# A hybrid encoder layer on eight cores: weight pieces, square sums, a shared normalisation and a later mask buffer

## The chip, the cores and the metric

The kernel runs on one Trainium2 chip, as one program on all 8 NeuronCores. Each core has five engines with an instruction queue each: TensorE (PE in the rows, with its weight loads as PEld), VectorE (DVE), ScalarE (ACT), GpSimd (POOL) and SyncE (SP), which here only issues DMAs. The metric is the device time of the slowest core in microseconds (us).

## What is computed

One layer over 512 new frames and, on the last core, 64 frames of a running stream. All values are float32.

```python
h   = x @ w_in    # RG-LRU x | RG-LRU gate | band q,k,v | FoX q,k,v | FoX forget logits
y_A = RG-LRU(causal depthwise conv4(x branch)) * gelu(gate)        # 8 blocks of 128 channels
y_B = chunk-band attention with a learned relative bias            # 4 heads
y_C = forgetting attention, bias from cumulated log forget values  # 4 heads
x   = LN1(alpha * x + concat(rms(y_A), rms(y_B), rms(y_C)) @ w_out)
x   = LN2(alpha * x + relu(x @ w_up)^2 @ w_down)
```

`D_MODEL` is 2048, the hidden width 8192, a head has 128 channels.

## The kernel before

Each core owns 74 rows (`T`) and projects a window of 512 frames (`W`), which its attention and its recurrence need. No core waits for another one. Every float32 operand of a big product is split into a high part (`w_hi`, `x_hi`, a ScalarE copy to fp32r) and a low part (`w_lo`, `x_lo`, VectorE: raw minus high), and each product runs as three passes: high by high, low by high, high by low.

**Weights.** The weights are a list of 184 units of 128 x 2048 elements (1 MB): 40 of `w_in` (x branch, gate, band, fox), 16 of `w_out`, 64 of `w_up`, 64 of `w_down`. `RING` is the order in which they and the context (`x_ctx`, transposed) are loaded by SyncE. Each entry goes to a raw buffer; from the last four units of `w_in` on there are 19 such buffers (6 `raw`, 5 `raw_x`, 2 `raw_rows`, `raw_y`, `raw_keys`, 3 `raw_r`, `raw_mask`), many of which lie over tensors that have served their purpose. `_slots()` plans with fixed costs which buffer an entry takes; SyncE walks through `RING` in that order and waits, ahead of each issue, until the buffer's last content has been split (`lo_done`, L421) or, the first time that a borrowed buffer is used, until the tensors under it are dead: `raw_mask` waits for `f_bias` and `k_out` (L426), `raw_r` for the last attention product (L429). `hi(n)` (L460) and `lo(n)` (L735) split entry n; three buffers `w_hi`/`w_lo` stand between them and TensorE.

**Stages.** Unit 0 of the x branch comes in four parts between nine pieces of the context (L1203), along with the forget logits (L1213). Then x units and gate units (L1228) take turns, while ScalarE, GpSimd and VectorE do the convolution (`conv`, L758 to L762) and the recurrence of one block (`lru_1`, `lru_2`; GpSimd L1121 and L1123). `c_sp` and `half_b` are small constants of the recurrence, made from `lambda_steps`. After them come band v (L1254 to L1256) and q, fox v and q, the keys, and attention head by head between the products. `square_sum` (L1261) multiplies the squares of y with a matrix of ones to get the sum over channels for the root mean square. The output projection (L1441) adds up in four banks of PSUM; LN1 takes statistics there (L974), normalises in four quarters on VectorE (`centred`, L985), transposes on TensorE (L1467) and splits again (L672, L990). Then `w_up` (L1497) and `w_down` (L1441) run, and LN2 with gain and shift ends the program (L1027 to L1039, L716, L719, L1188, L1190), with eight stores of the output by SyncE (L437). `keep_clock` issues products of the identity that nobody reads.

The forget values take a way through DRAM: TensorE, ScalarE, GpSimd's queue, back as `logf_window`; VectorE joins them to `logf_rows` (L850 to L852, signals `f_joined`) behind `lru_2` of block 6. ScalarE waits for `f_joined` before it copies the gate rows out of PSUM (L542), and TensorE waits for that copy (`g_rows`) before the first band q unit (L1228).

## Time and profile before

| | |
|---|---|
| three timed runs | 823.73 us median (823.11 to 824.56) |
| the profiled execution | 822.75 us |
| its span on the slowest core (core 5) | 821.2 us |
| spans of the other cores | 809.1 to 818.7 us |
| bytes moved by core 5's DMA engines | 207.32 MB, 252 GB/s over the span |

The span runs from the first to the last instruction of a core; some 1.6 us of the execution's time lie around it. Times in rows count from the start of the span of core 5. A matmul's duration overlaps with the next one's, so the distance of two starts is what one costs.

### The profile page before, as it was taken

What the parts mean: (1) busy time and instruction counts of PE and PEld (TensorE: products, weight loads), DVE (VectorE), ACT (ScalarE), POOL (GpSimd) and SP (SyncE); (2) the same over time, 40 slices, a digit from 0 to 9 for tenths busy, and PEclk for the clock granted to TensorE, in tenths of its full rate; (3) what the DMA queues carried; (4) which work ended last, traced back from release to release, by engine and by line L of the source; (5) the groups of instructions that cost most, each with busy time, mean ns of one, the idle gap of its engine ahead of it and who ended that gap; (6) DMA issues with size and microseconds to landing.
All of it is one profiled execution on the core that took longest, in us unless ns stands there. A gap on an engine that the chain in (4) does not pass through costs nothing.

```text
span 821.2 us, 10181 instructions; the slowest of 8 cores (809.1 to 821.2 us)
## 1 busy us (share of the span) xinstructions
PE 784.9 (96%) x3592; PEld 542.7 (66%) x3592; DVE 564.5 (69%) x482; ACT 490.6 (60%) x445; POOL 95.2 (12%) x87
## 2 busy tenths in 40 slices
PE   3999999899999999999998999999999999999994
PEld 2577777677788777886665666666666666555662
DVE  2677887864413554247878888888887888777786
ACT  3567877673311542237666777777776776665772
POOL 1013224121100110303412000000000000000001
PEclk9999999999999999999999999999999999999998
DMA  8983244447633335577699999999999999999972
GB/s 211 322 294 128 105 158 158 147 155 255 224 122 111 127 130 189 217 248 235 210 324 330 339 337 324 335 334 342 336 319 338 342 342 326 336 343 340 328 258 81
DMA packets 32993, 207.32 MB, mean 252 GB/s; under 512 B 4512, under 2 KB 4612, under 8 KB 9648
## 3 DMA queue, kind: packets, MB, share of 16 engines
q1 hardware_dynamic: 30352, 198.83, 72.6%
q0 software_dynamic: 2592, 7.84, 3.1%
q8 instruction: 29, 0.48, 0.2%
q14 instruction: 20, 0.16, 0.1%
HBM read 205.39 MB, written 1.26 MB: 252 GB/s over the span
## 4 chain that ended last, share of the span: by engine, by line
PE 69%; DMA 9%; DVE 7%; ACT 6%; issue 3%; POOL 3%; SPq 1%; DVEq 0%; ACTq 0%; POOLq 0%
PE psum L1497 22%; PE psum L1441 17%; PE psum L1203 7%; DMA raw_y<-in_w_down 6%; PE psum L1383 6%; PE psum L1256 3%; PE psum L1255 3%; PE psum L1254 3%; PE psum L1228 3%; DMA raw<-in_w_in 2%; DVE w_lo L735 2%; POOL t L1123 2%; POOL t L1121 2%; ACT w_hi L460 1%; SPq L431 1%
## 5 line engine op out<-in xcount | busy, mean ns | idle before, releaser
L735 DVE TENSOR_TENSOR w_lo<-raw,w_hi 128x2048 fp32r<-128x2048 f32 (+1 forms) x122 | 263.0, 2161 | 117.4 <-ACT w_hi L460 116.6
L460 ACT ACTIVATE w_hi<-raw 128x2048 fp32r<-128x2048 f32 (+1 forms) x124 | 221.3, 1790 | 126.0 <-PE psum L1256 42.3
L1441 PE MATMUL psum<-w_hi,h_parts 128*74 128x512 f32 x488 | 125.4, 394 | 3.3 <-DVE w_lo L735 3.1
L1441 PEld LDWEIGHTS psum<-w_hi,h_parts 128*74 128x74 f32 x488 | 68.4, 143 | 48.7 <-issue 8.9
L1203 PE MATMUL psum<-x_hi,w_hi 128*128 128x512 f32 x192 | 78.0, 406 | 14.6 <-DVE x_lo L735 12.6
L1497 PE MATMUL psum<-w_hi,x_hi 128*74 128x512 f32 x256 | 80.7, 397 | 0.7 <-DVE x_lo L990 0.7
L1497 PE MATMUL psum<-w_hi,x_lo 128*74 128x512 f32 x256 | 80.1, 394 | 0.0
L1497 PE MATMUL psum<-w_lo,x_hi 128*74 128x512 f32 x256 | 80.1, 394 | 0.0
L1203 PE MATMUL psum<-x_hi,w_lo 128*128 128x512 f32 x192 | 77.0, 401 | 0.0
L1203 PE MATMUL psum<-x_lo,w_hi 128*128 128x512 f32 x192 | 77.0, 401 | 0.0
L735 DVE TENSOR_TENSOR w_lo<-raw_x,w_hi 128x2048 fp32r<-128x2048 f32 (+1 forms) x29 | 63.1, 2180 | 13.4 <-ACT w_hi L460 13.3
L1441 PE MATMUL psum<-w_lo,h_parts 128*74 128x512 f32 x244 | 66.2, 393 | 0.0
L460 ACT ACTIVATE w_hi<-raw_x 128x2048 fp32r<-128x2048 f32 (+1 forms) x29 | 53.0, 1827 | 18.6 <-PE psum L1497 10.2
L1203 PEld LDWEIGHTS psum<-x_hi,w_hi 128*128 128x128 f32 x192 | 36.6, 191 | 27.2 <-issue 17.6
L1497 PEld LDWEIGHTS psum<-w_lo,x_hi 128*74 128x74 f32 x256 | 36.9, 144 | 22.6 <-issue 0.7
L1497 PEld LDWEIGHTS psum<-w_hi,x_lo 128*74 128x74 f32 x256 | 36.7, 143 | 22.6 <-issue 0.4
L1497 PEld LDWEIGHTS psum<-w_hi,x_hi 128*74 128x74 f32 x256 | 36.3, 145 | 22.0 <-issue 1.2
L1256 PE MATMUL psum<-w_hi,x_lo 128*128 128x512 f32 x128 | 50.8, 397 | 0.0
L1255 PE MATMUL psum<-w_lo,x_hi 128*128 128x512 f32 x128 | 50.8, 397 | 0.0
L1254 PE MATMUL psum<-w_hi,x_hi 128*128 128x512 f32 x128 | 50.6, 395 | 0.2 <-issue 0.2
L1441 PEld LDWEIGHTS psum<-w_lo,h_parts 128*74 128x74 f32 x244 | 34.9, 143 | 21.5
L735 DVE TENSOR_TENSOR w_lo<-raw_r,w_hi 128x2048 fp32r<-128x2048 f32 x17 | 38.9, 2292 | 10.0 <-ACT w_hi L460 10.0
(262 smaller groups left out, 1151.7 us busy)
## 6 DMA issues: line engine op xcount, KB each, us to landing
raw<-in_w_in SPq DMA_DIRECT2D x39, 1024.0 KB, 5.7
raw<-in_w_down SPq DMA_DIRECT2D x36, 1024.0 KB, 23.6
raw<-in_w_up SPq DMA_DIRECT2D x28, 1024.0 KB, 16.3
raw_x<-in_w_up SPq DMA_DIRECT2D x15, 1024.0 KB, 17.0
raw_r<-in_w_up SPq DMA_DIRECT2D x11, 1024.0 KB, 16.7
raw<-in_w_out SPq DMA_DIRECT2D x9, 1024.0 KB, 7.8
raw_x<-in_w_down SPq DMA_DIRECT2D x7, 1024.0 KB, 23.2
raw_y<-in_w_down SPq DMA_DIRECT2D x6, 1024.0 KB, 23.6
```

The lines of the kernel that those rows point to most:

```text
L460: act.activation(WH[i % NW][:, a:b], raw, ACT.Copy).then_inc(hi_done, 1)
L735: dve.tensor_tensor(low, raw, high.bitcast(F32), ALU.subtract).then_inc(lo_done, 1)
L1121: pool.tensor_tensor(T1[:, :], T1[:, :], KEEP[:, :], ALU.mult).then_inc(t_kept, 1)
L1123: pool.tensor_tensor(T1[:, :], T1[:, :], FIRST[:, :], ALU.add).then_inc(t1_done, 1)
L1203: mm = pe.matmul(PS[:, bank, :], w, x[:, k, :], start=(k + p == 0), stop=(k == KT - 1 and p == 2))
L1228: mm = pe.matmul(PS[0:T, bank, :], x, w[:, at:at + 512], start=(k + p == 0), stop=(k == KT - 1 and p == 2))
L1254: pe.matmul(PS[:, bank, :], XH[:, k, tok], a, start=(k == 0), stop=False)
L1255: pe.matmul(PS[:, bank, :], XH[:, k, tok], b, start=False, stop=False)
L1256: mm = pe.matmul(PS[:, bank, :], XL[:, k, tok], a, start=False, stop=(k == KT - 1))
L1383: mm = pe.matmul(PS[:, h, :], w, x[:, k, :], start=(k + p == 0), stop=(k == KT - 1 and p == 2))
L1441: mm = pe.matmul(PS[0:T, 4 + c, :], x, w[:, 512 * c:512 * c + 512], start=False, stop=False)
L1497: mm = pe.matmul(PS[0:T, bank + c, :], x[:, k, :], w[:, at:at + 512], start=(k + p == 0), stop=(k == KT - 1 and p == 2))
```

## The change

It has nine parts, which the diff below shows at their core (the names of new semaphores and the transposed blocks' waits are left out of it).

1. `RING`: unit 0 begins with 128 of its columns, the last context piece is cut in two, and unit 1 comes in four parts of 512 columns, each with its own waits in `project_t`.
2. ScalarE and VectorE do `conv(0)` ahead of the split of the gates' weights, the constants and the split of unit 2; VectorE does unit 3's split before block 1's convolution too. GpSimd issues the loads `keep`, `first` and `logf_cached` only after the context piece of k = 8 has been copied.
3. `keep_clock(6, 16)` runs on TensorE ahead of everything, and the one before LN1 has 10 products instead of 8.
4. The three instructions on `logf_rows` stand ahead of `lru_2` of block 6.
5. Square sums: for y_A and y_B VectorE adds over the 8 or 4 tiles (`add_squares`), and one product with the ones follows. For y_C three products come ahead of output unit 10 and the fourth after that unit's first pass; the squares are taken from PSUM, ahead of the copy; a Sqrt of ScalarE is issued after the last copy of probabilities.
6. `FOX_LAST_MASK` is 6 instead of 4: the plan hands out `raw_mask` two units later.
7. LN1: quarters 1 and 3 are normalised on ScalarE, 0 and 2 on VectorE, which also takes the first block after the transposes. The low part of `w_up` unit 1 is made half by GpSimd and half by VectorE.
8. LN2: times gain stays in PSUM, times the deviation plus shift reads it there; the last quarter has one ScalarE instruction less.
9. The stores of rows 64 to 73 are issued by ScalarE.

```diff
-for _j, _parts in enumerate(((1, 1, 2), (2, 2), (2, 2), (2, 2))):
-    RING.append(("w", 0, 512 * _j, 512 * _j + 512))
+for _j, _parts in enumerate(((1, 1, 2), (2, 2), (2, 2), (2, 1, 1))):
+    RING.append(("w", 0, 512 * _j, 512 * _j + (512 if _j else 128)))
     _at = 4 * W * _j
     for _n in _parts:
         RING.append(("context", 0, _at, _at + W * _n))
         _at += W * _n
+        if _at == W:
+            RING.append(("w", 0, 128, 512))
 N_PARTS = 3
 for _u in range(1, N_U - N_PARTS):
-    RING.append(("w", _u, 0, CW))
+    for _c in range(4 if _u == 1 else 1):
+        RING.append(("w", _u, 512 * _c, 512 * _c + 512 if _u == 1 else CW))
     if _u in (1, U["gate", 4]):
         RING.append(("gates", 0 if _u == 1 else 1, 0, CW // 2))
 for _u in range(N_U - N_PARTS, N_U):
     for _c in range(4):
         RING.append(("w", _u, 512 * _c, 512 * _c + 512))
 PLACE = {c[:2]: n for n, c in enumerate(RING)}
+X1_FIRST = RING.index(("w", 1, 0, 512))
...
-FOX_LAST_MASK = 4
+FOX_LAST_MASK = 6
...
-                    for rows in (slice(0, 64), slice(64, T)):
-                        sp.dma_start(io["o_y"][rows, 512 * c:512 * c + 512], XO[rows, 512 * c:512 * c + 512]).then_inc(y_out, 16)
+                    sp.dma_start(io["o_y"][0:64, 512 * c:512 * c + 512], XO[0:64, 512 * c:512 * c + 512]).then_inc(y_out, 16)
...
-                hi(PLACE["w", 1])
-                hi(PLACE["gates", 0])
-                hi(PLACE["w", 2])
...
+                        hi(PLACE["gates", 0])
+                        act.wait_ge(vec_in, 16)
+                        chain(act.activation(LZ[:, 0, :], VEC[:, V_LAM:V_LAM + NA], ACT.Abs))
+                        act.activation(LZ[:, 0, :], LZ[:, 0, :], ACT.Exp, scale=-1.0).then_inc(l_exp, 1)
...
+                    if i == 0:
+                        act.wait_ge(l_u, 1)
+                        act.activation(LZ[:, 2, :], LZ[:, 1, :], ACT.Ln).then_inc(l_ln, 1)
+                        hi(PLACE["w", 2])
+                        next_hi(U["x", 0])
+                    else:
...
-                    act.activation(YF[:, NA + h, :], PS[:, heads_bank(h) + 3, 0:T], ACT.Copy).then_inc(yv, 1)
                     if h == NH:
                         act.wait_ge(ss, 2)
-                    act.wait_ge(yv, h + 1)
-                    act.activation(SQ[:, h % NH, :], YF[:, NA + h, :], ACT.Square).then_inc(sqd, 1)
+                    act.activation(SQ[:, h % NH, :], PS[:, heads_bank(h) + 3, 0:T], ACT.Square).then_inc(sqd, 1)
+                    act.activation(YF[:, NA + h, :], PS[:, heads_bank(h) + 3, 0:T], ACT.Copy).then_inc(yv, 1)
...
+                        else:
+                            act.activation(RSTD[:, 0:1], eps[0:T, :], ACT.Sqrt)
...
+                def row_shift(n):
+                    act.wait_ge(neg_mean, n + 1)
+                    act.wait_ge(rstd_done, n + 1)
+                    chain(act.activation(RSTD[:, 0:1], MV[:, 2:3], ACT.Copy, scale=RSTD[:, 1:2]))
                 row_sd(0)
                 act.wait_ge(k_out, 16 * 2 * NH)
+                row_shift(0)
+                for c in (1, 3):
+                    act.activation(XO[:, 512 * c:512 * c + 512], PS[0:T, 4 + c, :], ACT.Identity, bias=RSTD[:, 0:1], scale=RSTD[:, 1:2]).then_inc(xn_a, 1)
...
+                row_shift(1)
                 at = XO[:, 3 * 512:]
-                act.activation(at, PS[0:T, 7, :], ACT.Identity, bias=MV[:, 2:3]).then_inc(y_c, 1)
-                act.wait_ge(y_g, 1)
-                act.wait_ge(rstd_done, 2)
-                act.activation(at, at, ACT.Copy, scale=RSTD[:, 1:2]).then_inc(y_r, 1)
+                act.activation(at, PS[0:T, 7, :], ACT.Identity, bias=RSTD[:, 0:1], scale=RSTD[:, 1:2]).then_inc(y_c, 1)
+                for c in range(4):
+                    act.wait_ge(*((y_row, c + 1) if c < 3 else (y_last, 1)))
+                    act.dma_start(io["o_y"][64:T, 512 * c:512 * c + 512], XO[64:T, 512 * c:512 * c + 512]).then_inc(y_out, 16)
...
+                def add_squares(n, src):
+                    dve.wait_ge(*((sqa, 1) if n == 0 else (sqd, NH * n)))
+                    dve.tensor_reduce(SD[:, :], src[:, :, :].rearrange("p k c -> p c k"), AX.X, ALU.add).then_inc(sq_added, 1)
...
+                conv(0)
+                lo(PLACE["gates", 0])
...
+                lo(PLACE["w", 2])
+                next_lo(U["x", 0])
+                for i in range(1, NA):
...
+                        if i == NA - 1:
+                            dve.wait_ge(fr_in, 16)
+                            dve.tensor_copy(LOWN[:, :], LFR[:, O0:W])
+                            dve.tensor_tensor(LFC[:, 0:S0], LFC[:, 0:S0], LFR[:, 0:S0], ALU.add)
+                            dve.tensor_tensor(LFC[:, W:NK], LFC[:, W:NK], LFR[:, S0:W], ALU.add).then_inc(f_joined, 1)
                         lru_2(i - 1)
...
+                add_squares(0, SQA)
...
-                for c in range(4):
-                    centred(c)
+                centred(0)
+                centred(2)
+                x1_odd(0)
                 x1_lo(0)
                 x1_odd(1)
                 x1_lo(1)
-                dve.wait_ge(lo_done, ready("w", U_UP + 1))
+                u = U_UP + 1
+                dve.wait_ge(hi_done, ready("w", u))
+                dve.wait_ge(lo_done, ready("w", U_UP))
+                dve.wait_ge(up_half, 1)
+                dve.tensor_tensor(WL[u % NW][:, CW // 2:CW], raw_of(PLACE["w", u])[0][:, CW // 2:CW], WH[u % NW][:, CW // 2:CW].bitcast(F32), ALU.subtract).then_inc(lo_done, 1)
...
-                    return dve.scalar_tensor_tensor(at, PS[0:T, 4 + c, :], MV[:, 0:1], GR[:, part], ALU.subtract, ALU.mult)
+                    return dve.scalar_tensor_tensor(PS[0:T, 4 + c, :], PS[0:T, 4 + c, :], MV[:, 0:1], GR[:, part], ALU.subtract, ALU.mult).then_inc(y_gained, 1)
                 def y_shift(c):
                     at, part = y_parts(c)
-                    dve.scalar_tensor_tensor(at, at, RSTD[:, 1:2], BR[:, part], ALU.mult, ALU.add).then_inc(y_row, 1)
+                    dve.wait_ge(y_gained, c + 1)
+                    dve.scalar_tensor_tensor(at, PS[0:T, 4 + c, :], RSTD[:, 1:2], BR[:, part], ALU.mult, ALU.add).then_inc(y_row, 1)
                 y_gain(0)
+                row_rstd(1)
                 y_gain(1)
-                chain(y_gain(2))
-                row_rstd(1)
-                for c in range(3):
-                    y_shift(c)
+                y_shift(0)
+                y_gain(2)
+                y_shift(1)
+                y_shift(2)
...
+                pool.wait_ge(hi_done, X_PLACE[8] + 1)
                 pool.dma_start(KEEP[:, :], io["keep"]).then_inc(lru_in, 16)
                 pool.dma_start(FIRST[:, :], io["first"]).then_inc(lru_in, 16)
                 pool.dma_start(LFC[:, :], io["logf_cached"]).then_inc(z_par_in, 16)
...
+                        elif u == 1 and k % 4 == 0:
+                            pe.wait_ge(lo_done, X1_FIRST + k // 4 + 1)
...
-                def square_sum(src, count, bank):
-                    for k in range(count):
-                        mm = pe.matmul(PS[:, bank, 0:T], ones[:, :], src[:, k, :], start=(k == 0), stop=(k == count - 1))
-                    mm.then_inc(ss, 1)
+                def square_sum(n, bank):
+                    pe.wait_ge(sq_added, n + 1)
+                    pe.matmul(PS[:, bank, 0:T], ones[:, :], SD[:, :], start=True, stop=True).then_inc(ss, 1)
...
+                keep_clock(6, 16)
...
+                def last_fox_squares():
+                    pe.wait_ge(sqd, 2 * NH)
+                    pe.matmul(PS[:, 1, 0:T], ones[:, :], SQ[:, NH - 1, :], start=False, stop=True).then_inc(ss, 1)
...
+                    if k == N_FOX:
+                        pe.wait_ge(sqd, 2 * NH - 1)
+                        for h in range(NH - 1):
+                            pe.matmul(PS[:, 1, 0:T], ones[:, :], SQ[:, h, :], start=(h == 0), stop=False)
+                    row_products(U_O + k, YH[:, k, :], YL[:, k, :], last_fox_squares if k == N_FOX else None)
...
-                keep_clock(3, 8)
+                keep_clock(3, 10)
```

ScalarE's queue at the start, from the copy of unit 1's high part on. In the names, a number behind `w_hi` or `raw` is that of the buffer. Before:

```order
L460 ACTIVATE w_hi1<-raw4 128x2048 [waits raw_in4]
L456 ACTIVATE w_gates_hi<-raw5 128x1024 [waits raw_in5]
L460 ACTIVATE w_hi2<-raw0 128x2048 [waits raw_in0]
L507 ACTIVATE lambda_steps<-vectors 128x8 [waits vec_in]
L508 ACTIVATE lambda_steps<-lambda_steps 128x8 [waits act_chain]
L510 ACTIVATE lambda_steps<-lambda_steps 128x8 [waits lambda_u]
L517 ACTIVATE conv_in<-psum 128x512 [waits const_done,unit_done]
L521 ACTIVATE z_rows<-psum 8x512 [waits z_done,w_forget_lo]
```

and of the change:

```order
L466 ACTIVATE w_hi1<-raw5 128x512 [waits raw_in5]
L466 ACTIVATE w_hi1<-raw0 128x512 [waits raw_in0]
L466 ACTIVATE w_hi1<-raw1 128x512 [waits raw_in1]
L466 ACTIVATE w_hi1<-raw2 128x512 [waits raw_in2]
L517 ACTIVATE conv_in<-psum 128x512 [waits const_done,unit_done]
L521 ACTIVATE z_rows<-psum 8x512 [waits z_done,w_forget_lo]
L462 ACTIVATE w_gates_hi<-raw3 128x1024 [waits raw_in3]
L524 ACTIVATE lambda_steps<-vectors 128x8 [waits vec_in]
L525 ACTIVATE lambda_steps<-lambda_steps 128x8 [waits act_chain]
L532 ACTIVATE conv_hi<-conv0 128x512 [waits conv_done]
L535 ACTIVATE lambda_steps<-lambda_steps 128x8 [waits lambda_u]
L466 ACTIVATE w_hi2<-raw4 128x2048 [waits raw_in4]
```

The copies of the gates' weights and of unit 2 (`w_hi2`) have moved behind the copy of the first projection out of PSUM, and unit 1 is four copies.

VectorE's queue at the end of the recurrence of block 6. Before, from the split of a weight unit on:

```order
L735 TENSOR_TENSOR w_lo2<-raw4,w_hi2 128x2048 [waits hi_done]
L776 TENSOR_TENSOR u<-u,t1 128x512 [waits factor_done]
L778 SCALAR_TENSOR_TENSOR u<-a,vectors,u 128x1 [waits dve_chain]
L779 SCALAR_TENSOR_TENSOR r<-a,u 128x512 [waits dve_chain]
L780 COPY lru_out<-r 128x1 [waits dve_chain]
L781 COPY y<-r 128x74
L850 COPY logf_own<-logf_window 4x74 [waits logf_rows_in]
L851 TENSOR_TENSOR logf_rows<-logf_rows,logf_window 4x448
L852 TENSOR_TENSOR logf_rows<-logf_rows,logf_window 4x64
L735 TENSOR_TENSOR w_lo0<-raw5,w_hi0 128x2048 [waits hi_done]
L735 TENSOR_TENSOR w_lo1<-raw0,w_hi1 128x2048 [waits hi_done]
```

and of the change:

```order
L760 TENSOR_TENSOR w_lo2<-raw2,w_hi2 128x2048 [waits hi_done]
L866 COPY logf_own<-logf_window 4x74 [waits logf_rows_in]
L867 TENSOR_TENSOR logf_rows<-logf_rows,logf_window 4x448
L868 TENSOR_TENSOR logf_rows<-logf_rows,logf_window 4x64
L801 TENSOR_TENSOR u<-u,t1 128x512 [waits factor_done]
L803 SCALAR_TENSOR_TENSOR u<-a,vectors,u 128x1 [waits dve_chain]
L804 SCALAR_TENSOR_TENSOR r<-a,u 128x512 [waits dve_chain]
L805 COPY lru_out<-r 128x1 [waits dve_chain]
L806 COPY y<-r 128x74
L760 TENSOR_TENSOR w_lo0<-raw3,w_hi0 128x2048 [waits hi_done]
L760 TENSOR_TENSOR w_lo1<-raw4,w_hi1 128x2048 [waits hi_done]
```

The three instructions on `logf` stand ahead of the wait for `factor_done` (GpSimd's L1123) and of the scan (`r<-a,u`).

SyncE's queue from the first unit of `w_up` on. Before:

```order
L431 DMA raw0<-in_w_up 128x2048
L431 DMA raw1<-in_w_up 128x2048
L431 DMA raw_mask<-in_w_up 128x2048
L431 DMA raw_x1<-in_w_up 128x2048
L431 DMA raw2<-in_w_up 128x2048
L431 DMA raw_x2<-in_w_up 128x2048
L431 DMA raw3<-in_w_up 128x2048
L431 DMA raw_r2<-in_w_up 128x2048
```

and of the change:

```order
L438 DMA raw4<-in_w_up 128x2048
L438 DMA raw5<-in_w_up 128x2048
L438 DMA raw_x1<-in_w_up 128x2048
L438 DMA raw0<-in_w_up 128x2048
L438 DMA raw_mask<-in_w_up 128x2048
L438 DMA raw_x2<-in_w_up 128x2048
L438 DMA raw1<-in_w_up 128x2048
L438 DMA raw_r2<-in_w_up 128x2048
```

`raw_mask`, which waits for `f_bias`, holds unit 4 of `w_up` instead of unit 2. Units 2 and 3 take buffers that come free with `lo_done`.

## Rows read from the trace of the kernel before

**Rows 1.** The page: the span, and the busy share of the DMA engines in its 40 slices

```profile
span 821.2 us, 10181 instructions; the slowest of 8 cores (809.1 to 821.2 us)
...
DMA  8983244447633335577699999999999999999972
```

**Rows 2.** What TensorE waited for: us in total, times, longest us

```profile
PE psum L1441 <- DVE w_lo L735: 3.1, 7, 0.7
PE psum L1228 <- ACT gate_rows L542: 2.2, 1, 2.2
PE psum L1467 <- DVE own_rows L985: 2.0, 4, 1.2
PE psum L1203 <- DVE w_lo L735: 2.0, 2, 1.6
PE psum L1441 <- DVE y_lo L886: 1.5, 1, 1.5
```

**Rows 3.** TensorE in order of time: start us, us, what [idle before it]

```profile
12.02 0.77 PE L1203 MATMUL psum<-x_hi,w_hi 128*128 128x512 f32 x1 [12.02 <-DVE x_lo L735]
...
37.13 0.47 PE L1203 MATMUL psum<-x_hi,w_hi 128*128 128x512 f32 x1 [1.60 <-DVE w_lo L735]
```

**Rows 4.** Busy us by stretch: PE PEld DVE ACT POOL, granted clock, DMA share, GB/s

```profile
11.00:21.00 10.00, 8.42 (x19) 4.53 (x20) 4.78 (x7) 4.84 (x8) 0.00 (x0) 1.00 1.00 335
21.00:35.00 14.00, 14.00 (x61) 8.95 (x60) 7.51 (x8) 7.71 (x8) 0.00 (x0) 1.00 0.99 315
164.60:168.00 3.40, 3.40 (x9) 2.20 (x8) 2.29 (x1) 3.28 (x4) 0.00 (x0) 0.50 0.77 210
396.00:400.00 4.00, 4.00 (x25) 2.96 (x24) 3.89 (x4) 1.91 (x3) 3.55 (x3) 1.00 0.01 4
400.00:412.00 12.00, 12.00 (x70) 8.45 (x67) 8.93 (x8) 8.82 (x12) 0.00 (x0) 1.00 0.95 262
412.00:422.00 10.00, 8.47 (x42) 5.42 (x42) 6.34 (x12) 7.01 (x11) 0.00 (x0) 1.00 1.01 319
```

**Rows 5.** VectorE in the first 50 us, in order of time

```profile
28.99 1.23 DVE L735 TENSOR_TENSOR x_lo<-raw_context,x_hi 128x1024 fp32r<-128x1024 f32 x1 [1.04 <-ACT x_hi L452]
...
36.90 1.22 DVE L735 TENSOR_TENSOR w_gates_lo<-raw,w_gates_hi 128x1024 fp32r<-128x1024 f32 x1
...
41.68 0.16 DVE L811 TENSOR_SCALAR lambda_steps<-lambda_steps 128x8 f32<-128x8 f32 x1
...
48.14 2.28 DVE L735 TENSOR_TENSOR w_lo<-raw,w_hi 128x2048 fp32r<-128x2048 f32 x1
```

**Rows 6.** VectorE near 160 us, in order of time

```profile
158.79 0.69 DVE L776 TENSOR_TENSOR u<-u,t 128x512 f32<-128x512 f32 x1 [1.26 <-POOL t L1123]
...
162.07 0.21 DVE L852 TENSOR_TENSOR logf_rows<-logf_rows,logf_window 4x64 f32<-4x64 f32 x1
```

**Rows 7.** The chain that ended last, in order of time: start us, us, what

```profile
163.21 4.21 PE psum L1228 x12
...
207.41 1.74 PE psum L1261 x16
...
729.06 24.12 DMA raw_y<-in_w_down
```

**Rows 8.** What the queue of SyncE waited for

```profile
SPq L426 <- POOL bias L1113: 12.8, 1, 12.8
```

**Rows 9.** SyncE's issues in order of time

```profile
398.62 0.33 SPq L431 DMA_DIRECT2D raw_mask<-in_w_up  x1
...
412.15 0.33 SPq L431 DMA_DIRECT2D raw_r<-in_w_up  x1
```

**Rows 10.** VectorE before 400 us: the copy that frees a buffer raw_x

```profile
389.75 2.29 DVE L735 TENSOR_TENSOR w_lo<-raw_x,w_hi 128x2048 fp32r<-128x2048 f32 x1
```

**Rows 11.** All engines at the end, in order of time

```profile
813.74 3.08 DVE L1039 SCALAR_TENSOR_TENSOR own_rows<-own_rows,row_rstd,shift_rows 74x512 f32<-74x512 f32 x3
814.56 4.82 SPq L437 DMA_DIRECT2D o_y<-own_rows  x8
```

More of the change, by code:

```diff
@@ L497, in _ @@
                 act.activation(RSTD[:, 0:1], eps[0:T, :], ACT.Copy)
-                for n in range(PLACE["w", 1]):
+                for n in range(X1_FIRST):
                     hi(n)
@@ L502, in _ @@
                         act.activation(WF8[:, :, 0:NH], FRAW[:, :, :], ACT.Copy).then_inc(wf_hi, 1)
[L503 to L510 removed]
+                for n in range(X1_FIRST, PLACE["w", 1] + 1):
+                    hi(n)
                 act.wait_ge(const_done, 2)
@@ L802, in _ @@
                         dve.tensor_tensor(WF8[:, :, NH:2 * NH], FRAW[:, :, :], WF8[:, :, 0:NH].bitcast(F32), ALU.subtract).then_inc(wf_lo, 1)
-                lo(PLACE["w", 1])
-                lo(PLACE["gates", 0])
-                lo(PLACE["w", 2])
+                for n in range(X1_FIRST, PLACE["w", 1] + 1):
+                    lo(n)
                 dve.wait_ge(vec_in, 16)
@@ L817, in _ @@
                 dve.tensor_scalar(c_sp[:, 1, :], LZ[:, 3, :], -4.0, None, ALU.mult).then_inc(l_par, 1)
-                for i in range(NA):
+                lo(PLACE["w", 2])
+                next_lo(U["x", 0])
+                for i in range(1, NA):
                     if i == NA - 1:
```

76 lines of the change are left out of this document (37 added, 39 removed).

## The prediction, made before the changed kernel was run

> **What bounds the kernel now.** I read the page first. The DMA engines are busy in tenths 9 from the middle of the program almost to its end and half idle before [rows 1]: the weights come as fast as they can in the second half. Then who TensorE waits for [rows 2]. The waits are few: 3.1 us in seven pieces for low parts of `w_down`, 2.2 us for the copied gate rows, 2.0 us in LN1, 2.0 us for the first low parts, 1.5 us for the last scaled y; and it stands still until 12.02 us [rows 3]. So TensorE is the bound up to 400 us, and there a wait removed from it is time gained. The chain of work that ended last [rows 7] tells what holds in `w_down`: it runs over a transfer for 24 us up to 753 us and not over products, so the 3.1 us are those in which TensorE has caught up with the stream of weights. From 400 us on, TensorE's time counts only as far as the stream is ahead. I reckon on core 5, the slowest, whose span is 821.2 us [rows 1] in an execution of 822.75 us, 1.0 us under the median of 823.73; the gain is taken off the median.
>
> **The start.** Unit 1's first product stands at 37.13, after an idle 1.6 us for its low part [rows 3]. With four parts, that part is there within 1.5 us of its arrival, and unit 0 ends the stretch. The next to last context piece (two tiles) is split at 28.99 + 1.23 = 30.2 [rows 5]; four tiles of five products follow it at 14.00 / 61 = 0.23 us [rows 4]: 30.2 + 4.6 = 34.8, a gain of 2.3. `keep` and `first` (0.5 MB) leave the first 20 us, which at 335 GB/s [rows 4] is 1.6 us, but they come back before unit 1 has landed; I take 2.5 in all, bounds 0 and 3.9. The lower bound is this: what was ahead of the first projection's copy now lies behind it. VectorE's constants, convolution and the split of a unit took from 41.68 to 48.14 + 2.28 = 50.4, 8.7 us; the gates' split adds 1.2 [rows 5], the copy out of PSUM and the split of the convolution's result about 1.3, so unit 2 is ready some 11.2 us after unit 0 ends, and TensorE asks for it after 48 x 0.23 = 11.1 us. That hides it just; a late w_hi there would cost up to a whole split, 2.3 us. The extra keep_clock products: from 11 to 21 us products came at 8.42 / 19 = 0.44 us, 0.23 later [rows 4], which is 1.2 and then 2.4 GHz. Were TensorE alone the limit there, 19 x 0.21 = 4.0 us would be won; but unit 0 ended at 37.13 - 1.60 = 35.5 [rows 3], and the arrivals leave 35.5 - 34.8 = 0.7 of it, contained in the 2.3.
>
> By the Trainium skill (TensorE: Matmul & The Clock Gate, Part 1: The HAM clock gate) the half clock is the default state and activity lifts it, so these products should hand over a fast clock. The granted clock printed for 11 to 21 us is 1.00 [rows 4], which does not fit the distances; by the rule alone the start would give the 4.0.
>
> **The forget copies.** The three copies end at 162.07 + 0.21 = 162.3, and VectorE had waited 1.26 us for GpSimd ahead of 158.79 [rows 6]; there is room for them in that wait, so ScalarE's copies begin some 3.8 us sooner. The 2.2 us [rows 2] go. What is late next is the split of the second band v unit. VectorE comes to it 0.9 sooner, at 161.4, and is through at 163.7 (2.3 as in [rows 10]); TensorE had been free at 163.21 - 2.2 = 161.0 [rows 2, 7], and asks for it 12 products later, at 163.8. That is 0.3 at most. Behind the wait TensorE ran at a granted clock of 0.50 for 3.4 us [rows 4], which is 1.7 us lost; without an idle stretch I count it as won. 3.9 in all, bounds 2.0 and 3.9.
>
> **The square sums.** The 16 records of y_A's eight products took 1.74 us [rows 7], 0.22 a product, so y_B's four are 0.87. With one product each it is 1.5 + 0.65, 2.1 us. VectorE's sums over 592 and 296 elements run while it waits for weights; they have several us before TensorE asks.
>
> **The stream.** SyncE stood 12.8 us before `raw_mask` [rows 8], until 398.62 [rows 9], and from 396 to 400 nothing moved [rows 4]. 12 us at 262 GB/s then bring three transfers and 10 us at 319 three more [rows 4], so the one issued at 412.15 [rows 9] is in at 422. In the new order unit 2 of `w_up` takes `raw_x1`, free at 389.75 + 2.29 = 392.0 [rows 10], and unit 3 the next that is split; five transfers have the 20.1 us from 392.0 to 412.15, and at 262 GB/s 5.3 MB pass. The one issued at 412.15 (it waits for the last attention product, which this doesn't move) then finds an empty queue. A single transfer from 398.62 on, the first of the three in 12 us, takes between 4 and 6 us; it is in at 418, a lead of 4.0. Bounds: 2.0, if the two before it are late, and 5.5. Behind it the engines are never idle, so the lead lasts until TensorE catches up at about 750 us.
>
> **TensorE after 400 us.** To use 4.0 it needs 4.0 - 3.1 = 0.9 us besides. The last scaled y is earlier: no table load behind the sum and the sum itself one unit earlier, which empties the 1.5 us wait [rows 2]. The preload of the table lies ahead of a w_hi and costs TensorE perhaps 0.3 inside the unit. LN1 splits its 2.0 us of waits [rows 2] over two engines, another 1 to 3, and ScalarE's two quarters displace nothing that TensorE asks for. Two more keep_clock products cost 0.5, under VectorE's statistics. All this beyond 0.9 is spent waiting for weights, so I set it to nothing; the stage gives 4.0.
>
> **The end.** Last come three shifts in 3.08 us, to 816.8, and eight stores issued in 4.82 us to 819.4, 0.60 each [rows 11], so the four stores of the last two quarters end 2.6 behind the last row. With two queues it is two stores, 1.2 us: 1.4 won. The shifts took 1.0 each where GpSimd worked alongside; with one operand in PSUM and a later start of GpSimd I expect 0.8 each: 0.6. 2.0 in all, bounds 1.0 and 2.8.
>
> By the Trainium skill (SBUF — State Buffer, Who interferes with whom) a VectorE instruction with two SBUF inputs contends with a GpSimd one that reads SBUF, and one with a single SBUF input does not. By it the shifts would take under 0.75 each, 0.8 won instead of 0.6. No row here shows the new form.
>
> **Sum.** 2.5 + 3.9 + 2.1 + 4.0 + 2.0 = 14.5. 821.2 - 14.5 = 806.7 for core 5's span, and 823.7 - 14.5 = 809.2 for the time. The other cores (from 809.1 us up [rows 1]) have the same start, forget and square terms; none should end behind core 5.
>
> **Rivals.**
> - *The stream gives no lead* (0.15): the slots behind `raw_mask` are the tight ones, and the queue waits for them instead. For it: 262 GB/s from 400 to 412, far below the 335 before, so something besides the order slows it. Then the stage gives 0 to 1, and all else is waited away: 823.7 - 10.5 = 813.2.
> - *The lead is larger than TensorE can use* (0.12): over 7 us, and then all of its own gains count, 3.1 + 1.5 + 3 = 7.6: 823.7 - 18.1 = 805.6. For it: SyncE's whole 12.8. Against it: the issue at 412.15 does not move.
> - *The start gives nothing* (0.12): the context arrives later because of the cuts, or unit 2 is late by what was won: 823.7 - 12.0 = 811.7.
> - *Slower* (0.03): some 120 transfers follow the one at 412.15; each at 3.25 us instead of 3.13 (323 GB/s instead of 335) takes the 14.5 back, and from there on the kernel is slower; at 320 it is 825. That all cores reach this stage sooner and side by side would be the cause. The 262 speaks for it, a share of 9 tenths in twenty slices without a dent [rows 1] against.
> - *Half clock elsewhere* (a part of the forecast's own range): a new idle stretch before 385 us costs 1.7: 810.9.
>
> The forecast itself, with its terms within their bounds, has 0.55, and 806.5 to 812 for its own range. The rest, 0.03, is a change that does less than it says. The range that leaves out no more than 2 in 10 is 804.5 to 814.5. A measurement of this kernel tells about 0.2%, 1.6 us: faster 0.95, the same 0.02, slower 0.03.
>
> **What would show it.** Start: unit 1's first product at 34 to 35 us, no wait for unit 2. Forget: no wait for `gate_rows`, no granted 0.50 after 160 us. Squares: two records instead of 16 and 8. Stream: the DMA engines not idle while TensorE is in output units 6 to 9, SyncE's wait for `bias` under 5 us, and TensorE waiting 3 to 7 us in `w_down` for `w_lo`, more than now. End: 1.3 us between the last row and the last store's issue. I am wrong if the wait for `w_lo` in `w_down` grows past 8 us (stream), or vanishes (the lead was larger).

## The result, and the profile of the changed kernel

| | before | changed |
|---|---|---|
| timed, median | 824.14 us (823.11 to 826.04, 4 runs) | 813.7 us (812.45 to 817.63, 4 runs) |
| ratio | | 0.9883, 95% interval 0.9848 to 0.9917 |
| the profiled execution | 822.75 us | 814.32 us |
| spans of the cores in it | 809.1 to 821.2 us, mean 814.4 | 806.1 to 812.8 us, mean 809.7 |

All times, ratios and intervals in this document are of executions in which neither half of the chip ran slower than the other at a lower clock.

The kernel is 9.6 to 10.4 us faster, by ratio or by medians. The forecast was 14.5, and its range (804.5 to 814.5) holds the time at its upper edge; the forecast's own narrower range (806.5 to 812) doesn't. The time is nearest to the 813.2 of the first rival, a stream without a lead, whose account is not what happened on core 5, as the rows will show. Core 5, on which I had reckoned, did nearly what was forecast: 12.8 us less. But it is no longer the slowest.

The page first, of core 1, which is the slowest now:

```profile
span 812.8 us, 10260 instructions; the slowest of 8 cores (806.1 to 812.8 us)
...
DMA  8993344448823455688999999999999999999962
```

Against [rows 1] the steady nines of the second row begin in the 20th slice instead of the 21st: the dense part of the stream starts a slice, 20 us, earlier (on core 1, where [rows 1] are of core 5). Next the spans of the cores:

```profile
core 1: 812.8 us, clock 0.991
...
core 4: 806.1 us, clock 0.989
core 5: 808.4 us, clock 0.991
...
core 7: 812.2 us, clock 0.991
```

Before, cores 1, 4, 5 and 7 had 811.0, 812.2, 821.2 and 809.9. Cores 1, 3 and 7 are 1.6 to 2.3 us **slower** than before. To see where, I took from both traces the start of the first product of several stages (us; the last column is the mean of the eight cores in two later executions, of which more below):

| start of | core 5 before, changed | core 1 before, changed | mean, second pair |
|---|---|---|---|
| unit 1 | 37.1, 35.5 | 33.4, 34.2 | 35.4, 34.2 |
| band v | 148.2, 146.3 | 144.4, 146.4 | 146.9, 144.9 |
| band v unit 2, behind the forget wait | 182.1, 176.7 | 176.6, 176.8 | 179.7, 175.3 |
| `w_out` | 374.1, 366.3 | 368.5, 366.5 | 371.6, 365.0 |
| `w_up` | 437.6, 427.2 | 432.0, 427.3 | 435.1, 425.8 |
| `w_down` | 621.7, 611.1 | 617.3, 611.3 | 619.7, 609.8 |
| the last product | 809.5, 797.6 | 799.3, 801.9 | 801.8, 793.4 |
| end of the span | 821.2, 808.4 | 811.0, 812.8 | 813.4, 804.2 |

Core 1 loses at two places. At the start it had been early, at 33.4 us, and is now at 34.2, and then waits for unit 2, which it did not before. And in `w_down` its 6.0 us of lead turn into a loss: 182.1 us before, 190.7 now. What TensorE waited for on core 1, to be held against [rows 2]:

```profile
PE psum L1491 <- DVE w_lo L760: 5.8, 12, 1.0
PE psum L1255 <- DVE x_lo L760: 4.2, 2, 2.7
...
PE psum L1280 <- DVE w_lo L760: 1.2, 1, 1.2
PE psum L1528 <- DVE own_rows L1021: 0.7, 1, 0.7
```

L1491 is `row_products`, L1280 the gate product with unit 2, L1528 the transposes of LN1. The waits for `gate_rows` and `y_lo` are gone, LN1 has 0.7 instead of 2.0, and `w_down` has 5.8 where core 1 had none. On the other seven cores it is 2.2 to 3.7. The stretches of `w_down` on core 1:

```profile
611.00:650.00 39.00, 39.00 (x181) 24.52 (x180) 30.49 (x14) 27.56 (x17) 1.03 (x2) 1.00 1.00 334
650.00:700.00 50.00, 48.74 (x211) 29.57 (x210) 39.80 (x19) 32.91 (x18) 0.00 (x0) 1.00 1.00 338
700.00:750.00 50.00, 45.56 (x190) 25.96 (x188) 36.19 (x16) 30.18 (x16) 0.00 (x0) 1.00 1.00 335
```

TensorE idles 1.3 us and then 4.4, with the DMA engines full at 335 GB/s: it has caught up with the stream, which on this core it did not before. A stop costs some 0.17 us more than the idle time printed for it, since a product is printed 0.40 us long and the next one starts 0.23 behind it; so the 12 stops account for some 7.8 of the 8.6 us that `w_down` takes longer.

The rows that answer to [rows 3] and [rows 6], in order of time; first TensorE on core 5, then VectorE at the last parts of unit 1 and TensorE at unit 2 on core 1, then VectorE there near 160 us:

```profile
35.47 0.40 PE L1255 MATMUL psum<-x_hi,w_hi 128*128 128x512 f32 x1
```

```profile
35.81 1.29 DVE L760 TENSOR_TENSOR w_lo<-raw,w_hi 128x512 fp32r<-128x512 f32 x2 [2.17 <-ACT w_hi L466]
```

```profile
46.87 0.65 PE L1280 MATMUL psum<-w_hi,x_hi 128*74 128x512 f32 x2 [1.22 <-DVE w_lo L760]
```

```profile
157.07 0.20 DVE L868 TENSOR_TENSOR logf_rows<-logf_rows,logf_window 4x64 f32<-4x64 f32 x1
157.20 0.67 DVE L801 TENSOR_TENSOR u<-u,t 128x512 f32<-128x512 f32 x1
```

On core 1 unit 1's last parts come late (2.17 us of waiting), and behind them VectorE has the convolution, the constants and unit 2. The three forget instructions end at 157.3 instead of 162.3 (on core 5), and nothing waits ahead of `u`. The stretches that answer to [rows 4], on core 1:

```profile
164.60:168.00 3.40, 3.40 (x16) 2.72 (x16) 1.86 (x3) 3.38 (x3) 1.26 (x1) 1.00 0.87 349
...
396.00:400.00 4.00, 4.00 (x23) 2.80 (x23) 3.78 (x4) 2.17 (x4) 0.00 (x0) 1.00 1.02 256
400.00:404.00 4.00, 4.00 (x27) 2.90 (x25) 2.16 (x2) 3.82 (x6) 0.00 (x0) 1.00 0.83 252
404.00:412.00 8.00, 8.00 (x39) 5.04 (x39) 5.62 (x12) 5.70 (x10) 0.00 (x0) 1.00 1.02 311
```

The granted clock is 1.00 where it was 0.50 on core 5 (core 5 has no 0.50 there any more either; core 1 had none before), and the empty stretch before 400 us is full. On core 1 that stretch had been from 388 to 392 us, and what followed it there, in the kernel before, differs from [rows 4] of core 5:

```profile
388.00:392.00 4.00, 4.00 (x25) 2.92 (x24) 3.81 (x4) 3.81 (x6) 3.82 (x2) 1.00 0.02 4
...
396.00:400.00 4.00, 4.00 (x23) 2.94 (x22) 3.77 (x6) 3.99 (x7) 0.00 (x0) 1.00 1.04 431
400.00:404.00 4.00, 4.00 (x23) 2.60 (x22) 2.29 (x1) 2.17 (x3) 0.00 (x0) 1.00 1.04 360
```

Core 1 had moved 431 and 360 GB/s behind its empty stretch, where core 5 moved 262; now it moves 256 and 252. SyncE's wait of [rows 8] is now

```profile
SPq L433 <- POOL bias L1158: 1.2, 1, 1.2
```

The sum of squares of y_A, which [rows 7] show as 16 records in 1.74 us, is on core 5 now two records, and the next product stands 0.14 us behind their start:

```profile
201.82 0.34 PE L1313 MATMUL psum<-y_rstd,ones 128*128 128x74 f32 x2
201.96 0.44 PE L1280 MATMUL psum<-w_hi,x_hi 128*74 128x512 f32 x1
```

Last the end on core 1, to be held against [rows 11], and below it the closing instruction of two queues (count, ns min/median/max, start):

```profile
805.31 0.73 DVE L1081 SCALAR_TENSOR_TENSOR own_rows<-psum,row_rstd,shift_rows 74x512 f32<-74x512 f32 x1
...
806.12 3.07 SPq L443 DMA_DIRECT2D o_y<-own_rows  x4
...
806.62 1.39 DVE L1081 SCALAR_TENSOR_TENSOR own_rows<-psum,row_rstd,shift_rows 74x512 f32<-74x512 f32 x2
807.34 1.26 POOL L1240 TENSOR_TENSOR own_rows<-own_rows,shift_rows 74x512 f32<-74x512 f32 x1
```

```profile
L406 POOLq DRAIN  x1: 5218/5218/5218, 807.3 to 807.3; - x1
...
L406 SPq DRAIN  x1: 7/7/7, 811.2 to 811.2; - x1
```

The shifts have come down from 1.03 to 0.73 and 0.70 us, and the last store is issued 0.6 behind the last row instead of 2.6. But the span ends 3.6 us behind that issue, where before it was 1.8. SyncE is through at 811.2; GpSimd's DRAIN ends at 807.31 + 5.22 = 812.5, and the program is over when all queues are.

### The profile page after: what moved, and what is told of

It is laid out like the page before. It is cut to its first block, busy times and chain, and to the rows that moved or that the text cites. A ratio compares the mean times of both kernels' runs of the same rounds, so it can differ in the third digit from the quotient of the medians.

```text
span 812.8 us, 10260 instructions; the slowest of 8 cores (806.1 to 812.8 us)
## 1 busy us (share of the span) xinstructions
PE 784.3 (96%) x3608; PEld 542.9 (67%) x3608; DVE 565.8 (70%) x491; ACT 490.4 (60%) x452; POOL 90.6 (11%) x87
## 4 chain that ended last, share of the span: by engine, by line
PE 62%; DMA 13%; DVE 9%; ACT 6%; issue 4%; POOL 3%; SPq 2%; DVEq 0%; POOLq 0%; ACTq 0%
PE psum L1558 21%; PE psum L1491 13%; DMA raw_y<-in_w_down 10%; PE psum L1255 6%; PE psum L1433 6%; DVE w_lo L760 3%; PE psum L1307 3%; PE psum L1306 3%; PE psum L1308 3%; DMA raw<-in_w_in 3%; PE psum L1280 2%; ACT w_hi L466 2%; POOL t L1168 2%; SPq L438 2%; POOL t L1166 1%
## 5 line engine op out<-in xcount | busy, mean ns | idle before, releaser
L760 DVE TENSOR_TENSOR w_lo<-raw,w_hi 128x2048 fp32r<-128x2048 f32 (+2 forms) x126 | 264.2, 2105 | 111.5 <-ACT w_hi L466 110.6
L466 ACT ACTIVATE w_hi<-raw 128x2048 fp32r<-128x2048 f32 (+2 forms) x128 | 221.6, 1738 | 125.5 <-PE psum L1308 42.0
L1491 PE MATMUL psum<-w_hi,h_parts 128*74 128x512 f32 x488 | 125.8, 394 | 5.8 <-DVE w_lo L760 5.8
L1491 PEld LDWEIGHTS psum<-w_hi,h_parts 128*74 128x74 f32 x488 | 68.1, 143 | 52.0 <-issue 13.3
L760 DVE TENSOR_TENSOR w_lo<-raw_x,w_hi 128x2048 fp32r<-128x2048 f32 (+1 forms) x29 | 63.2, 2181 | 14.5 <-ACT w_hi L466 14.4
L1491 PE MATMUL psum<-w_lo,h_parts 128*74 128x512 f32 x244 | 66.2, 393 | 0.0
L1491 PEld LDWEIGHTS psum<-w_lo,h_parts 128*74 128x74 f32 x244 | 34.8, 143 | 21.4
## 6 DMA issues: line engine op xcount, KB each, us to landing
raw_x<-in_w_up SPq DMA_DIRECT2D x15, 1024.0 KB, 15.8
```

Of the source, the lines that this page charges most:

```text
L466: act.activation(WH[i % NW][:, a:b], raw, ACT.Copy).then_inc(hi_done, 1)
L760: dve.tensor_tensor(low, raw, high.bitcast(F32), ALU.subtract).then_inc(lo_done, 1)
L1491: mm = pe.matmul(PS[0:T, 4 + c, :], x, w[:, 512 * c:512 * c + 512], start=False, stop=False)
```

## Experiments

All ratios are to the kernel before, run on the same chip in the same hour, with 95% intervals. These runs were taken on three chips (numbers 5, 13 and 0), on which the kernel before takes 818 to 819 us. For the first measurement, with 824 us, no number is on record. I call it the first chip, but whether the chip or the hour makes the difference is not shown. "Mean span" is that of the eight cores in the profiled execution.

### What holds on another chip

The two kernels without any edit. 

> The changed kernel once more, as the measure for the other runs of this call. Theory 1 (the start gathers the cores: before, four cores reach unit 1 at 33 us and four at 37 to 38, after it all at 34 to 35.5): the same gathering here, spans of the eight cores within 7 us of each other, 813 to 814.5 us, and the kernel before again with spans 10 us apart. Theory 2 (which core is slow at the start is chance of one execution): other groups in the kernel before, and a median of both that moves by 2 us or more.

> The kernel before, for its trace on this chip. Theory 1 (whether w_down waits for its weights depends on how fast this chip's memory feeds eight cores): if the stream from 110 to 20 MB before its end takes over 281 us, TensorE waits in w_down on two or more cores (185 us and more for it); if it takes 279 or less, w_down takes 182 to 183 us on all cores. Theory 2 (the waits come from the order of the buffers alone): the same 3.1 us of waits on the slowest core at either rate. In both cases unit 1 is reached near 33 us on some cores and near 37 on others.

> The changed kernel, as the measure for the other runs of this call. By theory 1 of the run before it: w_down 182 to 184 us on most cores where 90 MB of stream take 279 us or less, and then a gain of 11 to 12 us over the kernel before; 185 to 190 us where they take over 281, and then a gain of 9 to 10 us. By theory 2 the gain is the same on both kinds of chip.

| | time | ratio | unit 1 on the cores | `w_down` on the cores | mean span |
|---|---|---|---|---|---|
| after_again | 807.7 | 0.9861 (0.9847 to 0.9876) | 32.9 to 35.1 | 182.1 on six, 183.6, 185.1 | 803.4 |
| before_again | 818.96 | | 32.7 to 37.2 | 182.1 on all | 813.4 |
| after_third | 807.6 | 0.9866 (0.9843 to 0.9890) | 33.4 to 35.1 | 182.1 to 185.9 | 804.2 |

The 90 MB from 110 to 20 MB before the stream's end took 281.3 and 282.0 us (means of the cores, before and changed) on the first chip, and 278.6, 278.7 and 279.1 here; which small packets are counted moves such a figure by up to 1 us, in all traces alike. So theory 1 of before_again holds: `w_down` takes 182.1 us, products 0.23 apart without a gap, unless the stream is slow or TensorE early, and the waits of the forecast's first paragraph belong to the first measurement. By the ratios the gain is 11.0 to 11.4 us here and 9.6 there, but the intervals overlap, so that the gain itself differs is not shown. Of after_again's theories each is half right: which cores start late changes with every execution of the kernel before, but some always do, and the slowest core is one of them. The new start narrows the spread of unit 1 from 4.5 to about 2 us and leaves its early edge where it was. The second pair in the stage table is before_again and after_third.

### The mask slot, undone and alone

```diff
-FOX_LAST_MASK = 6
+FOX_LAST_MASK = 4
```

> The changed kernel with FOX_LAST_MASK 4. Theory 1 (the later slot gave the stream 2 to 4 us and w_down waits for the stream on every core): the DMA engines stand still again near 390 us, the last weights land 2 to 4 us later, the wait for w_lo in w_down grows by as much, and the kernel is 2.5 to 4 us slower, 816.5 us or so. Theory 2 (the lead is not used, TensorE is the bound to the end): under 1 us slower, and the waits in w_down grow by nothing.

> The kernel before with FOX_LAST_MASK 6 and nothing else. Theory 1 (the stream's lead is worth only what TensorE can use, and in the kernel before w_down waits for weights on no core or on one or two): the DMA engines no longer idle near 395 us, the last 110 MB start 2 to 4 us sooner, and the kernel within 0.7 us of the kernel before. Theory 2 (the lead of 4 us is worth 3 us or more by itself): 0.3 to 0.5% faster.

mask_back: 810.2 us, ratio 0.9895 (0.9881 to 0.9910), against 0.9861: 2.5 us slower. SyncE's wait and TensorE's on its core 1:

```profile
SPq L433 <- POOL bias L1158: 12.9, 1, 12.9
```

```profile
PE psum L1491 <- DVE w_lo L760: 2.8, 6, 0.9
```

`w_down` takes 186.1 to 188.3 us on four cores, which end at 807.3 to 808.9, and 182.1 to 183.6 on the others, which end at 802.3 to 804.8 as they do with the new slot. Its stream has 119 MB left 4.3 us later in the mean (418.2 against 413.9), about the 4.0 of the forecast.

mask_alone: 818.05 us, ratio 1.0002 (0.9993 to 1.0011). The empty stretch has gone and 110 MB are left 3.0 us sooner than in before_again (means of the cores), but TensorE gets nothing from it: `w_down` takes 182.1 us on all cores with and without. The same stretch on core 0 of mask_alone and, below, on core 6 of before_again; TensorE does the same 25 products in both:

```profile
396.00:400.00 4.00, 4.00 (x25) 2.92 (x24) 3.89 (x4) 3.00 (x5) 3.98 (x2) 1.00 0.94 276
```

```profile
396.00:400.00 4.00, 4.00 (x25) 2.89 (x24) 3.89 (x4) 2.97 (x5) 4.00 (x2) 1.00 0.01 4
```

So the mask slot is worth 2.5 us behind the other parts and 0 without them, on chips where the kernel before takes the same 818 to 819 us. It is no gain of its own; it makes room for theirs.

### The start, undone

`RING`, the orders up to unit 2 and GpSimd's loads as before, and no `keep_clock(6, 16)`; the core of it:

```diff
-for _j, _parts in enumerate(((1, 1, 2), (2, 2), (2, 2), (2, 1, 1))):
+for _j, _parts in enumerate(((1, 1, 2), (2, 2), (2, 2), (2, 2))):
...
-                keep_clock(6, 16)
```

> The changed kernel with the start of the kernel before: RING's pieces, the order of ScalarE and VectorE up to unit 2, GpSimd's early loads, no keep_clock ahead of everything. Theory 1 (the new start is worth 1.6 us on the cores that were late and costs 1 to 2 us on those that were early, where unit 2 is now late): unit 1 at 33 us on four cores and at 37 on four, no wait for unit 2, and the slowest core no slower than now: 811 to 813.5 us, faster than the changed kernel or the same. Theory 2 (the new start is a gain on all cores, as forecast): slower by 1.6 to 2.5 us, 815.3 to 816.2.

810.3 us, ratio 0.9896 (0.9879 to 0.9912): 2.6 us slower. Unit 1 stands at 33.9 to 37.3 us, in the mean at 35.5 against 34.0, the mean span is 805.5 against 803.4. My theory 1 fell: the loss on early cores is small, since in after_again and after_third only two cores of sixteen wait for unit 2, by 0.7 and 0.8 us. By time the start is worth what the forecast took, 2.5. The traces say the same less sharply: 2.2 in the mean span, and 1.2 on the slowest core (807.4 against 806.2).

### The forget copies, undone

```diff
-                        if i == NA - 1:
-                            dve.wait_ge(fr_in, 16)
...
+                    elif i == 7:
+                        dve.wait_ge(fr_in, 16)
```

> The changed kernel with the three instructions on logf_rows behind the scan of block 6, as before. Theory 1 (all that TensorE gains before 385 us starts the stream of w_up sooner, and counts to the end): the wait of 2.2 us for gate_rows is back, with granted 0.50 behind it on one or more cores, and the kernel is 2.2 to 3.9 us slower, 816 to 817.6. Theory 2 (the stream of weights sets the end whatever TensorE did before): the wait is back and the kernel at most 0.7 us slower, w_down waiting that much less.

808.6 us, ratio 0.9875 (0.9858 to 0.9892): 0.9 us slower than after_again, within the intervals. In the trace the price is plain on all cores; TensorE on core 4 and the stretch behind the wait:

```profile
PE psum L1279 <- ACT gate_rows L551: 1.8, 1, 1.8
```

```profile
164.00:168.00 4.00, 4.00 (x19) 3.22 (x18) 0.68 (x2) 3.81 (x6) 1.29 (x1) 1.00 0.87 322
```

From the first band v unit to the second it is 17.4 us instead of 15.8, and the mean span is 805.3 instead of 803.4. There is no 0.50 behind a wait of 1.8; behind a wait of 2.1 or 2.2 on all cores it came in the kernel before on cores 5 and 6 of the first trace and on cores 5, 6 and 7 of before_again. So the wait was worth 1.6 to 1.9 on every core, and the half clock 1.5 more where it fell (up to the third band v unit, 33.8 us against 32.3). The slowest core is only 0.4 later (806.6 against 806.2), as after_again's slowest was one with stops in `w_down`. Neither theory holds: the first asked for 2.2 to 3.9 us, the second for a wait made up in `w_down`; the mean core pays 1.9 and the time shows 0.9.

### LN1, undone

```diff
-                centred(0)
-                centred(2)
-                x1_odd(0)
+                for c in range(4):
+                    centred(c)
```

and ScalarE's two quarters, the halves of the low part, and 10 products back to 8. 

> The changed kernel with LN1 as before: four quarters on VectorE, first block after the transposes on ScalarE, both low parts of w_up units 0 and 1 on GpSimd, 8 products of keep_clock. Theory 1 (forecast: what TensorE gains behind 400 us is waited away in w_down): LN1 takes 1.2 us longer, w_down waits 1.2 us less, no change in the time. Theory 2 (w_down does not wait on this chip, or the buffers come free sooner too): LN1 takes 1.2 us longer and the kernel is 1 to 1.5 us slower.

808.4 us, ratio 0.9873 (0.9854 to 0.9893) against 0.9866. From `keep_clock` to the first `w_up` product it is 6.5 us instead of 5.2, and `w_down` 182.1 on seven cores instead of up to 185.9; the mean span grows by 0.7, and the slowest core is at 805.2 instead of 806.8. As theory 1 has it, the slowest core loses nothing: there 1.3 us of TensorE behind 400 us are waited for anyway. On the mean core about half of them count.

### Two mends and the start's clock

Two things of the profile after looked mendable: unit 2's split, which stood behind the logarithm of the constants, and GpSimd's last sum, behind which its DRAIN ends last. ScalarE's copy of unit 2 goes ahead of the Ln, VectorE's split ahead of the wait for it:

```diff
+                        hi(PLACE["w", 2])
...
+                lo(PLACE["w", 2])
...
-                pool.tensor_tensor(at, at, BR[:, part], ALU.add).then_inc(y_last, 1)
+                dve.tensor_tensor(at, at, BR[:, part], ALU.add).then_inc(y_last, 1)
```

> The changed kernel with two edits. One: the split of unit 2 stands ahead of the logarithm of the constants on both engines. Two: VectorE adds the last quarter's shift instead of GpSimd. Theory 1 (unit 2 is ready at 46.8 us whatever TensorE does, and GpSimd's closing DRAIN of 4 us after its last sum now ends last): unit 2's split ends 2 us sooner and nobody waits for it; last product to end of span 9.4 to 9.6 us instead of 10.8; 1.3 us faster on all cores and up to 1.5 more on those that were early: 1.3 to 2.5 us in all. Theory 2 (the stores' landing sets the end): 10.6 to 10.8 us as now, and the kernel within 0.8 us of the changed one.

> The changed kernel with the two edits (unit 2's split earlier, last shift on VectorE) once more, as the measure for the next two runs. Theory 1: 12 to 13 us faster than the kernel before, 9.4 to 9.6 us from the last product to the end; the slowest core is one with waits in w_down. Theory 2 (the 1.2 us over the changed kernel were noise): 11 us faster.

Ratios 0.9851 (0.9833 to 0.9869), 806.3 us, and 0.9866 (0.9849 to 0.9883, from two executions, 807.2 us): not to be told from the changed kernel by time. The trace tells: the mean spans are 802.6 and 802.5 instead of 804.2, and from the last product to the end it is 9.5 to 10.0 us instead of 10.8; no core waits for unit 2. The split of unit 2 and the last sum on VectorE, and the two DRAINs, on core 1 of two_mends:

```profile
41.22 2.28 DVE L760 TENSOR_TENSOR w_lo<-raw,w_hi 128x2048 fp32r<-128x2048 f32 x1
```

```profile
801.74 0.68 DVE L1092 TENSOR_TENSOR own_rows<-own_rows,shift_rows 74x512 f32<-74x512 f32 x1
```

```profile
L406 POOLq DRAIN  x1: 5220/5220/5220, 799.7 to 799.7; - x1
...
L406 SPq DRAIN  x1: 7/7/7, 805.0 to 805.0; - x1
```

The DRAIN is as long, but GpSimd's last instruction, the product with the gain, is over at 801.0, and the DRAIN ends at 804.9 beside SyncE's 805.0. This settles where the end had gone. Then the clock of the start, once with more products in TensorE's first waits and once with none ahead:

```diff
-[(k, forget, k) for k in range(KT)] if i == 0
+[(k, forget, k) for k in range(KT)] + [(0, fill_clock, 10), (1, fill_clock, 6)] if i == 0
```

```diff
-                keep_clock(6, 16)
```

> The two edits, and 10 and 6 more keep_clock products behind k = 0 and k = 1 of unit 0, where TensorE waits 2.7 and 1.5 us for the context and then runs at half clock from 13 to 20 us. Theory 1 (that half clock costs the start up to 3 us, since TensorE is never idle again before unit 1): no 0.50 near 14 us, unit 1's first product at 32 to 33 us instead of 34.2 on average, then up to 1 us of wait for unit 2, and 0.5 to 1.5 us faster. Theory 2 (the arrivals set the start, as forecast): unit 1 at 34 us as before and the same time.

> The two edits without keep_clock(6, 16) ahead of everything. Theory 1 (those products only lift the clock for the first ten and it falls again in the next wait): no printed 0.50 near 14 us, products 0.43 to 0.44 us apart until about 21 us, unit 1 reached at the same time within 0.5 us, the same time. Theory 2 (they hand over a fast clock, as the forecast weighed): unit 1 reached 1.5 us or more later, and slower by as much.

start_filled: 805.1 us, ratio 0.9841 (0.9828 to 0.9854). no_first_clock: 805.2 us, 0.9837 (0.9823 to 0.9851). Unit 1 stands in the mean at 33.0 and 34.2 us, against 33.9 in two_again and 34.0 to 34.4 in the other kernels with the new start on these chips; the mean spans are 801.2, 802.7 and 802.5. The stretch from 13 to 20 us on core 5 of the changed kernel, of start_filled and of no_first_clock:

```profile
13.00:20.00 7.00, 4.57 (x13) 2.64 (x13) 3.67 (x4) 4.21 (x5) 0.00 (x0) 0.67 1.00 336
```

```profile
13.00:20.00 7.00, 6.08 (x33) 4.21 (x32) 3.86 (x4) 4.22 (x6) 0.00 (x0) 1.00 0.99 328
```

```profile
13.00:20.00 7.00, 5.32 (x16) 2.94 (x15) 3.18 (x4) 3.93 (x5) 0.00 (x0) 1.00 0.99 330
```

The 1.00 in the last row is no reading: the first record of the granted clock on that core stands at 18.7 us, and until then its products are 0.43 apart, as in these two rows; behind 18.8 they are 0.23 apart.

```profile
17.62 0.63 PE L1267 MATMUL psum<-x_lo,w_forget_split 128*8 128x512 f32 x1
18.05 0.63 PE L1256 MATMUL psum<-x_hi,w_hi 128*128 128x512 f32 x1
```

The 16 products ahead of everything buy nothing that the traces show. On core 5 of the changed kernel the first ten products that count stand 0.23 apart, from 9.4 to 13.8 us; TensorE waits 2.0 us among them and 2.4 behind them, the granted clock falls to 0.50 at 15.3 us and is back at 22.2. Without the 16 products the first ten are slow and the fast clock comes at 18.7 us. With the waits filled it stays, and unit 1 comes 0.9 sooner: not only the arrivals set the start. In start_filled the slowest core has 802.5 us; it is the best kernel of this study in the trace. By time it cannot be told from no_first_clock, whose profiled slowest core has 805.7.

## Why the prediction was right where it was, and the step that failed

The size for core 5, term by term from the stage table: start 1.9 (forecast 2.5), forget wait and half clock 3.5 (3.9), square sums 2.4 (2.1), together 7.8 (8.5); from `w_out` to the last product 4.1 (4.0); end 0.9 (2.0). In all 12.8 of 14.5.

**Start.** Right in its mechanism, 1.6 of 2.3 at unit 1. The arrivals were not 35.5 to 34.8 alone: TensorE ran at half clock from 13 to 20 us on most cores (core 5: 15.3 to 22.2) and was not idle behind that, so the products set part of it. By the Trainium skill (TensorE: Matmul & The Clock Gate, Part 1: The HAM clock gate) activity releases the half clock. The traces agree: behind the 16 products the next ten ran 0.23 us apart. That the start would then give 4.0 was my own step and missed, since the clock fell to 0.50 behind waits of 2.0 and 2.4 us; without the 16 products unit 1 came no later (no_first_clock), and only with the waits filled did a gain come, 0.9 us. The 1.00 that I read for 11 to 21 us in [rows 4] was no reading either: the first clock record of core 5 stands at 21.2 us. The wait for unit 2, which I priced at up to 2.3, came on two cores: 1.2 us on core 1, whose last parts of unit 1 were late, and 1.8 on core 7.

**Forget copies.** Right on core 5: no wait for `gate_rows`, no 0.50, and 0.2 of wait for the second band v unit. The half clock had fallen on cores 5 and 6 alone, so the other six could win only some 1.9 of the 3.9.

**Square sums.** Right: 2.4 on core 5 for 2.1, and 2.2 on core 1. No run undoes this part alone; the 2.4 are read from the stage in which it lies.

**Stream.** Right in size for core 5 and on the later chips: the last 119 MB begin 4.3 us sooner with the new slot (mask_back), and SyncE's wait fell to 1.2 us. The waits in `w_down` were to grow to 3 to 7 us. On core 5 they fell, from 3.1 to 2.5, and five cores of eight lie under 3; core 1 went from 0 to 5.8. Wrong in one thing: I took the lead as time won. It is time lent. Where `w_down` does not wait for weights, in the kernel before on these chips, it is worth 0 (mask_alone).

**End.** The step "the four stores of the last two quarters end 2.6 behind the last row. With two queues it is two stores, 1.2 us: 1.4 won" missed. The issues did come in that much sooner, even by 2.0; but GpSimd's DRAIN, which ends 3.9 us behind its last sum, had lain under the stores (before, it ended at 820.2 and SyncE at 821.0) and came out. The shifts gave what they should. By the Trainium skill (SBUF — State Buffer, Who interferes with whom) a VectorE instruction with at most one SBUF input, outside its two-port modes, does not contend with GpSimd. The trace agrees: two shifts took 0.70 us each beside GpSimd's two instructions, where the form with two SBUF inputs had taken 1.03, and an addition with two SBUF inputs takes 0.68 where GpSimd has nothing to do (two_mends).

**The step that failed** is the last of the sum: "The other cores have the same start, forget and square terms; none should end behind core 5." In the profiled executions the slowest core fell by 8.4 us, 6.1 less than forecast: 1.7 were missing on core 5, most of them at the end, and 4.4 are the distance from core 5 (808.4) to core 1 (812.8). I read one core, the slowest, and it was slow because it had started late and had the half clock at 164 us. Its start term has no counterpart on core 1, which was early: from 33.4 to 34.2 at unit 1, and 2.0 later at band v; its forget term was 1.8 and not 3.5.

Nor has its stream term. With TensorE 2.0 sooner at `w_out` and the lead of some 4 from the new slot, core 1 should have 110 MB left some 6 sooner; it has them 2.6 sooner (447.6 to 445.0; core 5 more than 11). In the kernel before it had made up for its empty stretch at 431 and 360 GB/s, and that is gone. The same stands in the traces of cores 3, 4 and 7 (about 400 to 420 GB/s from 396 to 404 us), and these are the four that were early; now all eight reach `w_out` within 1.6 us of each other, counted from each core's start, and none has it. That they get less because the others transfer at the same time is the cause that my rival *Slower* named. It fits, but no run tests it. Behind 110 MB the rate is hardly lower than before (282.0 us for 90 MB, from 281.3), so that rival's price did not fall due. TensorE comes to `w_down` 6.0 sooner, and the rest is waited away. In the first trace cores 1, 3 and 7 took 189.0 to 190.7 us for it against 182.1. The slowest core is now decided there.

Open: why the weights came 1.0 to 1.2% slower in the first measurement, which is nothing that a kernel of this study changed; and why core 1 there lost 8.6 us in `w_down` for 3.4 us of lead short.

## What to carry to other kernels

The time of a program on many cores is that of its latest core, and the core that is slowest in one trace may only have started late: take each term of a sum on the earliest core too. An earlier stream of weights is worth what TensorE can use of it, 0 alone and 2.5 us behind other gains, so try the two together and apart. When the last work is moved or shortened, look at the closing DRAIN of every queue, since one of them had been hidden.
